# Linear attention of one layer over two tiles of 128 tokens, woven into its last projections and the out layer

**Profile.** One profiled execution on the slowest core, in us unless ns is written; L12 is line 12 of the kernel. 1 busy time (PEld: TensorE's weight loads), 2 busy tenths in 40 slices (PEclk: granted clock), 3 DMA queues, 4 the chain that ended last, 5 costly groups with the idle time before them and its releaser, 6 DMA issues.

```text
span 1849.4 us, 21983 instructions
## 1 busy us (share of the span) xinstructions
PE 1803.9 (98%) x8603; PEld 1478.2 (80%) x8603; DVE 1118.4 (60%) x1623; ACT 1049.9 (57%) x1648; POOL 141.9 (8%) x130
## 2 busy tenths in 40 slices
PE   6999999989999999999999999999999999999998
PEld 5788888768788787888887888887788888778887
DVE  5666564746666668754476654477366547677443
ACT  6565565545656576754475654376265537666442
POOL 0000010410000001101001100001011100001000
PEclk9999999999999999999999999999899999999999
DMA  7455455024355352555463545454055455335551
GB/s 297 150 191 200 153 205 204 13 91 177 144 203 186 136 214 92 192 182 188 155 236 140 194 182 182 182 194 182 12 193 182 182 182 194 137 135 194 184 183 68
DMA packets 44472, 310.32 MB, mean 168 GB/s; under 512 B 5313, under 2 KB 5569, under 8 KB 7761
## 3 DMA queue, kind: packets, MB, share of 16 engines
q1 hardware_dynamic: 42912, 306.20, 44.7%
q10 hardware_dynamic: 1184, 1.67, 0.2%
q0 software_dynamic: 272, 1.05, 0.2%
HBM read 307.85 MB, written 1.05 MB: 167 GB/s over the span
## 4 chain that ended last, share of the span: by engine, by line
PE 90%; DVE 5%; ACT 3%; DMA 1%; issue 1%; ACTq 0%; DVEq 0%
PE ps L1670 27%; PE ps L1672 26%; PE ps L1671 26%; PE ps L1741 2%; PE ps L1911 1%; PE ps L1664 1%; DVE wlo L1026 1%; DVE wlo L1021 1%; ACT whi L606 1%; DMA raw<-in_w_parts 1%; PE ps L2039 1%; DMA const<-in_const_in 1%; PE ps L2209 1%; PE ps L1955 1%; ACT whi L610 1%
## 5 line engine op out<-in xcount | busy, mean ns | idle before, releaser
L1670 PE MATMUL ps<-whi,xhi 128*128 128x512 f32 x1600 | 639.2, 400 | 9.3 <-DVE wlo L1021 4.1
L1672 PE MATMUL ps<-whi,xlo 128*128 128x512 f32 x1600 | 626.7, 392 | 0.0
L1671 PE MATMUL ps<-wlo,xhi 128*128 128x512 f32 x1600 | 625.9, 391 | 0.0
L1026 DVE SCALAR_TENSOR_TENSOR wlo<-raw,gcol,whi 128x512 fp32r<-128x512 f32 x704 | 492.5, 763 | 181.4 <-ACT whi L610 181.3
L610 ACT ACTIVATE whi<-raw,gcol 128x512 fp32r<-128x512 f32 x704 | 449.5, 713 | 170.4 <-PE ps L1672 140.5
L1021 DVE TENSOR_TENSOR wlo<-raw,whi 128x2048 fp32r<-128x2048 f32 x110 | 253.0, 2304 | 205.6 <-ACT whi L606 205.1
L1670 PEld LDWEIGHTS ps<-whi,xhi 128*128 128x128 f32 x1600 | 302.6, 189 | 73.2 <-DVE wlo L1021 4.5
L1672 PEld LDWEIGHTS ps<-whi,xlo 128*128 128x128 f32 x1600 | 301.9, 189 | 64.4
L1671 PEld LDWEIGHTS ps<-wlo,xhi 128*128 128x128 f32 x1600 | 302.8, 189 | 58.5
L606 ACT ACTIVATE whi<-raw 128x2048 fp32r<-128x2048 f32 x110 | 210.1, 1915 | 142.8 <-PE ps L1672 100.1
L1670 PE MATMUL ps<-whi,hhi 128*128 128x512 f32 x688 | 270.4, 393 | 0.1
(11 more groups left out here) (213 smaller groups left out, 1175.3 us busy)
## 6 DMA issues: line engine op xcount, KB each, us to landing
raw<-in_w_parts SPq DMA_DIRECT2D x286, 1024.0 KB, 4.8
gain<-in_gains SPq DMA_DIRECT2D x10, 512.0 KB, 6.4
x<-in_x ACTq DMA_DIRECT2D x2, 512.0 KB, 12.2
arena<-in_bias_line POOLq DMA_DIRECT2D x1, 1024.0 KB, 9.3
out<-x SPq DMA_DIRECT2D x2, 512.0 KB, 2.6
const<-in_const_in ACTq DMA_DIRECT2D x1, 320.0 KB, 12.0
proj<-in_suffix_in ACTq DMA_DIRECT2D x1, 128.0 KB, 17.3
wlow<-in_gla_low ACTq DMA_DIRECT2D x1, 64.0 KB, 20.0
```

Of the source, the lines that this page charges most:

```text
L1026: nc.vector.scalar_tensor_tensor(out=lo[:, cols], in0=whole[:, cols], scalar=gcol[:, COLUMNS[n] + kk:COLUMNS[n] + kk + 1], in1=hi[:, cols] ...
L1670: nc.tensor.matmul(out_ap, a_hi, wh, start=first, stop=False)
L1671: nc.tensor.matmul(out_ap, a_hi, wl, start=False, stop=False)
L1672: return nc.tensor.matmul(out_ap, a_lo, wh, start=False, stop=last)
```

**Timings so far.**

| | us |
|---|---|
| time, median of 3 runs | 1851.92 (1850.79 to 1852.13) |
| profiled execution, its own time | 1851.23 |
| its span | 1849.4 |
| TensorE busy in the span | 1803.9 (98%) |
| VectorE busy | 1118.4 (60%) |
| ScalarE busy | 1049.9 (57%) |
| GpSimd busy | 141.9 (8%) |
| mean granted TensorE clock | 0.99 |

**Computes.**

```python
def gla_mixer(xn, w_in, w_gate_up, b_gate, head_norm, w_o):
    ...
    proj = xn @ w_in                      # widths 512 q, 512 k, 1024 v, 1024 g, 16 a_low
    log_gate = jax.nn.log_sigmoid((a_low @ w_gate_up + b_gate)) / 16.0
    ...
    def step(state, inp):                 # four chunks of 64 tokens, 4 heads, dk 128, dv 256
        qi, ki, vi, gi = inp
        cum = jnp.cumsum(gi, axis=2)
        inter = jnp.einsum('bhcd,bhde->bhce', qi * jnp.exp(cum), state)
        diff = cum[:, :, :, None, :] - cum[:, :, None, :, :]
        decay = jnp.exp(jnp.where(causal[None, None, :, :, None], diff, -jnp.inf))
        scores = jnp.einsum('bhid,bhjd,bhijd->bhij', qi, ki, decay)
        out = inter + jnp.einsum('bhij,bhje->bhie', scores, vi)
        last = cum[:, :, -1:, :]
        new_state = jnp.exp(last)[:, :, 0, :, None] * state + jnp.einsum(
            'bhcd,bhce->bhde', ki * jnp.exp(last - cum), vi)
        return new_state, out
    ...
    o = rms_norm(o, head_norm).reshape(b, s, GLA_DV)
    return (o * jax.nn.silu(g)) @ w_o
```

**Modification.** The attention is computed over two tiles of 128 tokens: within a tile, scores of 128 keys by 128 queries for each head, and one state that tile 0 hands to tile 1. The two diagonal 64x64 blocks of a tile are made as before, in blocks of 16 queries (`gla_diagonal`); the block between the two chunks of a tile is one 64x64 matmul for each head, with its decays in two factors (`gla_cross`); the scores' banks are zeroed ahead, and one masked copy for each tile takes them out. One update of 128 keys (`gla_update`) makes the state; `gla_from_state` applies it. The filler transposes of the stage are gone. The steps stand between the row blocks of projections 2 to 5 (`gla_between`, called ahead of row block k of projection j, tile t), and the turns of the result stand in projection 5 and the out layer (`gla_out`). The swished gate, the norm and the turn are done by tile and half. Projections 3 to 5 now share the two banks of projection 2. The diff below is cut to its core; a line of "..." marks what is left out.

```diff
...
-        EL = arena[:, 6400:6416]
-        GKN = GQK[:, 0:1024]
-        STATES = [GL, GC, proj[:, 0, 3072:4096]]
-        UPDATE_BANKS = (6, 4, 6)
+        GKN = GQK[:, 0:512]
+        STATE = GL
         GK = [proj[:, 0, 3072:3328], proj[:, 0, 3328:3840], proj[:, 0, 3840:4608], proj[:, 1, 3072:4096]]
         GKS = proj[:, 1, 4096:5120]
-        GS = proj[:, 0, 4608:5120]
+        GS = GC.rearrange("p (t f) -> p t f", t=NT)
+        CHUNKS = GL.rearrange("p (h n i) -> p h n i", h=4, n=4)
+        Q_SLOTS = GQI.rearrange("p (h n i) -> p h n i", h=4, n=4)
+        K_SLOTS = GKS.rearrange("p (h n i) -> p h n i", h=4, n=4)
+        Q_CHUNKS = GQK[:, 0:1024].rearrange("p (h n i) -> p h n i", h=4, n=4)
+        K_CHUNKS = GQK[:, 1024:2048].rearrange("p (h n i) -> p h n i", h=4, n=4)
+        UPTO = const[:, K_LE:K_LE + P].unsqueeze(1).to_broadcast([P, 4, P])
...
+            def gla_decays():
+                act.wait_ge(gdiff_ready, 1)
+                nc.scalar.activation(Q_SLOTS[:, :, 0:2, :], CHUNKS[:, :, 1:3, :], ACT.Exp, scale=1.0 / 16.0)
+                nc.scalar.activation(Q_SLOTS[:, :, 3, :], CHUNKS[:, :, 3, :], ACT.Exp, scale=1.0 / 16.0)
+                nc.scalar.activation(Q_SLOTS[:, :, 2, :], Q_SLOTS[:, :, 2, :], ACT.Exp, scale=1.0 / 16.0).then_inc(gx_ready, 1)
+                act.wait_ge(gdiff_ready, 2)
+                nc.scalar.activation(GKS, GKS, ACT.Exp, scale=1.0 / 16.0).then_inc(gx_ready, 1)
+                act.wait_ge(gdiff_ready, 3)
+                nc.scalar.activation(GQX, GQX, ACT.Exp, scale=1.0 / 16.0).then_inc(gx_ready, 1)
+            def gla_keys_copy():
+                act.wait_ge(kn_ps, 1)
+                act.wait_ge(qk_scaled, 1)
+                nc.scalar.activation(GKN, ps[:, 0, :], ACT.Copy).then_inc(kn_sb, 1)
+            def gla_swish(s, t, half):
                 act.wait_ge(qk_tr, s["n_qk"] + 4)
...
+                act.wait_ge(lin_evac if t == NT - 1 else lin_first, s["n_lin"] - 1 + half)
+                e, g = swish_half(t, half)
+                step(nc.scalar.activation(e, g, ACT.Exp, scale=-1.0))
                 step(nc.scalar.activation(e, e, ACT.Ln, bias=1.0))
                 nc.scalar.activation(e, e, ACT.Exp, scale=-1.0).then_inc(swish_ready, 1)
...
+            def gla_squares(t):
+                act.wait_ge(go_ready, t + 1)
+                for h in range(4):
+                    ins = nc.scalar.activation(SQUARES, acc_tile(t)[:, h * 256:(h + 1) * 256], ACT.Square, scale=256.0 ** -0.5,
+                                               accum_out=gstat[:, 0, 4 * t + h:4 * t + h + 1])
+                    if h < 3:
+                        step(ins)
+                ins.then_inc(sum_ready, 1)
+            def gla_root(s, t):
+                root(gstat, 4 * t, 4 * t + 4, s["n_var"] + t)
+            def gla_lin(s, part0, evac):
+                act.wait_ge(low_ready, 1)
+                nc.scalar.activation(LOW[0:16, :], ps[0:16, 0, SEQ:2 * SEQ], ACT.Copy).then_inc(rms_row, 1)
+                hi_to(part0 + 9)
+                evac(2, 0)
+                gla_gates()
+                hi_to(part0 + 10)
+                gla_copy(s, 0)
+                evac(2, 1)
+                gla_copy(s, 2)
+                gla_decays()
+                hi_to(part0 + 11)
+                evac(3, 0)
+                for a in range(4):
+                    act.wait_ge(gdiff_ready, 4 + a)
+                    nc.scalar.activation(GK[a], GK[a], ACT.Exp, scale=1.0 / 16.0).then_inc(gx_ready, 1)
+                evac(3, 1)
+                hi_to(part0 + 12)
+                evac(4, 0)
+                gla_keys_copy()
+                hi_to(part0 + 13)
+                gla_swish(s, 0, 0)
+                hi_to(part0 + 14)
+                evac(4, 1)
+                gla_swish(s, 1, 0)
+                hi_to(part0 + 15)
+                gla_squares(0)
+                gla_root(s, 0)
+                evac(5, 0)
+                gla_swish(s, 0, 1)
+                gla_squares(1)
+                turned_hi(s["then"], 0, 0)
+                evac(5, 1)
+            def mix_gla(s, part0):
+                turned_hi(s["then"], 0, 1)
+                hi_to(part0 + 4)
+                gla_swish(s, 1, 1)
+                gla_root(s, 1)
+                for half in range(2):
+                    turned_hi(s["then"], 1, half)
             for index, s in enumerate(STAGES):
                 kind = s["kind"]
                 if kind == "bound":
                     bound(s, STAGES[index + 1]["n_part"])
                 elif kind == "turn":
...
+                    if STAGES[index - 1]["kind"] != "mix_gla":
+                        for t in range(NT):
+                            for half in range(2):
+                                turned_hi(s, t, half)
...
+            def gla_decays():
+                dve.wait_ge(gl_ready, 1)
+                step(nc.vector.scalar_tensor_tensor(out=GC, in0=GC, scalar=0.0, in1=GL, op0=ALU.min, op1=ALU.subtract))
+                step(nc.vector.tensor_tensor_scan(GL, GQX, GC, 0.0, ALU.mult, ALU.add))
+                last = CHUNKS[:, :, :, 63:64]
+                nc.vector.tensor_tensor(Q_SLOTS[:, :, 2, :], CHUNKS[:, :, 3, :], last[:, :, 2, :].to_broadcast([P, 4, 64]),
+                                        ALU.add).then_inc(gdiff_ready, 1)
+                nc.vector.tensor_tensor(K_SLOTS[:, :, 2:4, :], last[:, :, 1:3, :].to_broadcast([P, 4, 2, 64]), CHUNKS[:, :, 1:3, :],
+                                        ALU.subtract)
+                step(nc.vector.tensor_tensor(K_SLOTS[:, :, 0, :], last[:, :, 0, :].to_broadcast([P, 4, 64]), CHUNKS[:, :, 0, :],
+                                             ALU.subtract))
+                nc.vector.tensor_tensor(K_SLOTS[:, :, 1, :], K_SLOTS[:, :, 0, :], last[:, :, 1, :].to_broadcast([P, 4, 64]),
+                                        ALU.add).then_inc(gdiff_ready, 1)
+                c16 = GL.rearrange("p (b n) -> p b n", n=16)
+                nc.vector.tensor_tensor(GQX.rearrange("p (b n) -> p b n", n=16), c16, c16[:, :, 7:8].to_broadcast([P, 64, 16]),
+                                        ALU.subtract).then_inc(gdiff_ready, 1)
+            def gla_key_decays(a):
+                w = 16 * (a + 1)
+                c64 = GL.rearrange("p (c n) -> p c n", n=64)
+                nc.vector.tensor_tensor(GK[a].rearrange("p (c n) -> p c n", n=w), c64[:, :, 16 * a + 7:16 * a + 8].to_broadcast([P, 16, w]),
+                                        c64[:, :, 0:w], ALU.subtract).then_inc(gdiff_ready, 1)
+            def gla_keys(a):
+                w = 16 * (a + 1)
+                dve.wait_ge(gx_ready, 4 + a)
+                g = GK[a].rearrange("p (c n) -> p c n", n=w)
+                nc.vector.tensor_tensor(g, g, GQK[:, 1024:2048].rearrange("p (c n) -> p c n", n=64)[:, :, 0:w],
+                                        ALU.mult).then_inc(qk_scaled, 1)
+            def gla_masked(t):
+                nc.vector.tensor_tensor(GS[:, t, :].rearrange("p (h n) -> p h n", h=4), ps[:, 6 + t, :].rearrange("p (h n) -> p h n", h=4),
+                                        UPTO, ALU.mult).then_inc(gs_sb, 1)
...
+            def gla_normed(t, half):
+                for h in (2 * half, 2 * half + 1):
+                    ins = nc.vector.scalar_tensor_tensor(
+                        out=Y[:, t, h * 256:(h + 1) * 256], in0=acc_tile(t)[:, h * 256:(h + 1) * 256],
+                        scalar=gstat[:, RS, 4 * t + h:4 * t + h + 1], in1=gain[:, h * 256:(h + 1) * 256],
+                        op0=ALU.mult, op1=ALU.mult)
+                    if (t, h) != (NT - 1, 3):
+                        step.mark(ins)
+                if (t, half) == (NT - 1, 1):
+                    ins.then_inc(gain_used, 1)
+            def gla_swished(s, t, half):
+                if (t, half) == (NT - 1, 1):
+                    dve.wait_ge(gain_used, s["n_gain"] + 1)
+                else:
+                    step.wait()
+                dve.wait_ge(swish_done, (1, 3, 2, 4)[2 * t + half])
+                cols = slice(half * BANK, (half + 1) * BANK)
+                nc.vector.tensor_tensor(Y[:, t, cols], Y[:, t, cols], swish_half(t, half)[0], ALU.mult).then_inc(y_ready, 1)
+            def gla_lin(s, part0):
+                dve.wait_ge(rms_row, 1)
+                nc.vector.tensor_tensor(LOW[0:16, :], ps[0:16, 0, 0:SEQ], LOW[0:16, :], ALU.mult).then_inc(low_scaled, 1)
+                step(nc.vector.memset(GQX, 1.0))
+                step(nc.vector.memset(GQX.rearrange("p (c n) -> p c n", n=64)[:, :, 0:1], 0.0))
+                lo_to(part0 + 9)
+                for h in range(4):
+                    dve.wait_ge(gate_ps, h // 2 + 1)
+                    ins = nc.vector.tensor_scalar(GC[:, h * 256:(h + 1) * 256], ps[:, 2 + h // 2, (h % 2) * 256:(h % 2 + 1) * 256],
+                                                  bgate[:, h:h + 1], None, ALU.add)
+                ins.then_inc(gz_ready, 1)
+                gla_decays()
+                lo_to(part0 + 10)
```

(199 more changed lines are left out.)

300 lines of the change are left out of this document (52 added, 248 removed).

**After the run.** The edit saved 1.1% of the run time.

The changed kernel took 1832.46 us in the median (1827.04 to 1836.05, 4 runs), the kernel before 1852.03 us beside it; the ratio is 0.989, with a 95% interval of 0.9874 to 0.9907. So about 20 us went. The span of the profiled execution is 1830.9 us, TensorE is busy for 1785.3 us of it, and the mean granted clock is 0.989.

The account below looks back on a forecast made before the run. TensorE was taken to set the time: its 44.5 us stretch shrinks to 14.9 us, so 29.6 us go, less 4 us of switching and waits, net 26 us. Predicted 1826 us, range 1817 to 1838.

Parts of the forecast that it names:

- the weaving: Remaining attention steps placed between projection matmuls, where the clock is full; part of the 29.6 us said to go.
- The step that TensorE's work alone would be left: Stretch from last projection matmul to out layer: TensorE's remaining work is 14.9 us in place of 44.5, 29.6 us go.
- switching and waits: Set against the gain in projections and out layer: about 1 us of switching plus two waits, 4 us together.
- The price of the waits: 1 to 2 us for scaled keys in projection 4, 1 to 2 us around the norm in the out layer.
- the wait for the scaled keys: TensorE waits for VectorE's scaled keys at the second tile of projection 4: 1 to 2 us.
- around the norm of the second tile in the out layer: TensorE waits there, in the out layer: 1 to 2 us.
- the other side: In-order queues block at every woven step, splits come late, waits exceed 30 us: near 1858 us; slower by over 0.2%, 0.03.
- there is room: VectorE, ScalarE and GpSimd work fits beside the projections' weight splits: busy 17.7 and 16.2 of 25 us in the stretch.
- The score matmuls: Attention on TensorE: eight groups of 16 small score matmuls at 1.10 us each, 8.8 us.
- The sixteen 256-column matmuls: Attention on TensorE: sixteen at 1.94/8 = 0.24 us each, 3.9 us.
- The cross block and the key transposes: Attention on TensorE: some 12 small cross matmuls and key transposes, estimated at 1.3 us.

Follow-up runs that it names:

- run 32: Not a follow-up run: "run" is a verb here; the score matmuls go 32 in 1.06 us at full clock.

**Why the total came out near the forecast: the arithmetic gained, the weaving did not, and the errors of the terms partly cancelled.**

**The main cause of the gain.** About 20 us went, 1852.03 to 1832.46 us, where the prediction had 26 us and 1826 us, and 20.1 us in the layer itself (129.37 to 109.29), timed from the turn of x beside its input weights to the same turn behind its out layer. The cause is the arithmetic over two tiles, with its shorter chain and fewer and better paired matmuls. With that arithmetic kept, but all steps of TensorE from the cross block to the first turn standing behind the last projection, the kernel took 1831.69 us and the layer 108.49 us. There the stretch between the last projection and the out layer was 22.0 us, where the kernel before has 44.5. Of the 20 us the order of the 64 small score matmuls is 4.5 to 5.7 us of the layer: that order alone, put into the kernel before, took the layer from 129.37 to 123.72 us, and taken out of the changed kernel brought it from 109.29 to 113.82 us. The rest, about 15 us, is the arithmetic itself (one update in place of three, one application of the state, no fillers between), with the norm, the gate and the turn done by tile and half; its parts were not taken one by one.

**The step that TensorE's work alone would be left.** The prediction counted 29.6 us of the stretch as going, 4 us coming back as switching and waits, net 26 us. So much was there to be had: with the five key products ahead of one weight split, the layer took 101.01 us in the profiled execution, 28.4 us less than before. As built it was 20.1 us less.

**The price of the waits, the step that failed.** The prediction gave 1 to 2 us to the wait for the scaled keys and nothing to the clock behind it. The wait was 2.78 us, and the granted clock was 0.50, its lower level, from behind the wait to 1294 us; matmuls of 0.23 us cost 0.43. Together that was 8.3 us of the layer, 109.29 against 101.01. With 22 filler transposes in the wait, which shorten nothing, the kernel took 1825.66 us and the layer 103.58 us, so most of it was clock: 5.7 us. That the steps would run at full clock because they stand between projections was assumed and not so. The prediction had read both signs in the kernel before, the 3.06 us wait for the keys and the clock of 0.50 behind it, but carried only the wait over. Its other wait, 1 to 2 us around the norm of the second tile in the out layer, measured 0.7 us. The time that it gave to the other side, 1858 us, would by its own sum have needed waits of some 36 us; all waits of TensorE in the layer came to 3.7 us.

**Why the keys were late.** The prediction said there is room, by the engines' busy shares, and this was too coarse. VectorE's four key decay differences took 7.09 us where they took 3.03 before, because GpSimd's products of queries and keys now ran beside them. With GpSimd held back until they were done, they had their old durations again (0.42 to 1.22 us each). That alone did not bring the keys earlier: the weight split and the query product that then ran beside GpSimd took 5.75 and 2.28 us where they took 2.65 and 1.21, and TensorE waited 3.03 us for GpSimd. What did bring them earlier was the order of VectorE's queue: with that 2.65 us split behind the keys, the wait was 0.2 us. The Trainium skill, SBUF — State Buffer, section "SBUF: two separate sides", says that VectorE and GpSimd share one pair of ports under an exclusive lock, held for a whole instruction, when the VectorE instruction has two SBUF inputs and the one of GpSimd reads SBUF. By that rule each difference waits for the product in progress, and the trace agrees: the shortest of the four went from 0.42 to 1.20 us and the longest from 1.22 to 2.31 us, while GpSimd's products last 1.3 to 2.0 us.

**The weaving.** The prediction put the gain down to the dropped work and the weaving together, and made the full clock between projections and the hidden waits part of every term. As built it earned nothing that could be measured (1832.46 us woven, 1831.69 not woven): what it hides, the wait for the keys and the half clock took. Where the clock was held in both, by fillers, the layer was 3.7 us shorter woven (103.58 against 107.25 us) and the median 5.9 us lower (1825.66 against 1831.52 us); how much of the latter arose ahead of the layer is not known. A woven step costs little: the first projection matmul behind it takes 0.1 to 0.2 us longer to the next start.

**Two terms that erred against each other.** The score matmuls were put at 8.8 us, from a group of 16 in 1.10 us before; they run 32 in 1.06 us at full clock, 4.2 us in all. The sixteen 256-column matmuls were put at 3.9 us by dividing the duration of a row of eight by eight; but each float32 matmul stands as two in the rows, so that four of them took 1.87 us in the kernel before, and 1.54 to 1.64 us woven at full clock: some 6.3 us for sixteen. The cross block and the key transposes, put at 1.3 us, took 1.7 us (1.08 and 0.59 us to the next start, one after the other at full clock). The two larger errors are 4.6 us one way and 2.4 us the other, so 14.9 us was 2.2 us too much, which is part of why 28.4 us were to be had where 26 were forecast. Put together, 26 us and 2.2 us more, less the some 6.8 us by which the wait and its clock passed the 1 to 2 us given to them, come to about 21 us, and 20.1 were measured. That the errors went against each other is luck.

**What stays open.** With the keys first, two of four executions had a mean clock of 0.989 in place of 0.993 or 0.994 and took 1831.6 and 1831.7 us, not 1823.0 and 1825.3. Whether the clock fell at the small score matmuls or elsewhere was not seen; the time ahead of the layer alone differed by up to 5.7 us between profiled executions. The same holds for the changed kernel's own range: 1827.04 us at 0.993, 1836.05 us at 0.988.

**What to carry to other kernels.**

Before weaving a serial step into dense matmuls, trace back each operand that it waits for: here a wait of about 3 us cost itself and some 2 to 6 us more in granted clock, and that can undo all that the weaving hides. Room on an engine's busy share is not room on its path: see which pairs of VectorE and GpSimd instructions newly run side by side, and that moving one of them may only move the pairing. And split a combined change into its parts early; here the arithmetic and the loop order carried the gain, and what the weaving can add, some 4 to 6 us, had still to be earned by holding the clock.

**What the runs showed of the hardware.**

- **Small matmuls that alternate between the two halves of the output partitions overlap.** 32 instructions (16 matmuls of 16 columns, contraction over all 128 partitions, outputs at partition 0 or 64) took 1.13 us in alternation and 2.13 us one half after the other, in the changed kernel at full clock; at 0.50 it was 1.55 to 1.62 against 3.11 us. The Trainium skill, TensorE: Matmul & The Clock Gate, section "Part 3: Packing small matmuls — row/col tiling", says that matmuls at different positions of the array run concurrently; the halved times agree.
- **The granted clock fell behind 5 to 6 us of small matmuls without any idle time.** In the kernel with all attention steps behind the last projection TensorE was busy throughout from 1287 to 1296 us and the clock was 1.00 until 1292, 0.68 to 1294 and 0.50 after. With four transposes of 128 columns behind each group of 32 it stayed at 1.00.
- **GpSimd is slowed in its turn by VectorE.** Its product of the swished gate took 1.28 to 1.29 us with VectorE idle and 4.42 us in the changed kernel at 1281.76 us, beside VectorE's weight splits (4.47 us with the keys ahead of one split). Four key decay differences of VectorE took 7.09 us beside GpSimd's products and 3.03 us without them.
